# Attention without choice for four query tiles, places within the third product, and six of eight weight pieces behind the decode gathers

## The chip, the cores and the metric

The kernel runs on the 8 cores of one Trainium2 chip, one launch. Every core computes one sequence of the prompt group (2,048 tokens) and 16 of the 128 decode samples; the cores exchange nothing and share only the HBM. The metric is device time in microseconds of the slowest core. PE is the matmul engine, ACT, DVE and POOL the other three, SP the queue that only issues transfers; POOL also issues transfers, those that cast float32 to bfloat16 and the gathers among them.

## What is computed

One inference step of a trunk of two layers. Each layer projects the normed input with `w_in`, runs a convolution mixer, a pooling mixer and a sparse attention, and projects back with `w_out`. The attention is what the change touches:

```python
s = einsum('ntgrd,ncgd->ngrtc', qg, kc) * scale           # queries against compressed keys
p_c = masked_probs(s, cmp_end[None, :] <= pos[:, None])
imp = einsum('ngrtc,cs->ngts', p_c, overlap)              # share of every block of 64 keys
forced = (j == 0) | (j == cur) | (j == cur - 1)
score = where(j <= cur, where(forced, BIG, imp), -BIG)
_, idx = top_k(score, min(N_SEL, NS))                     # N_SEL = 8
# attention over the 8 chosen blocks, causal mask; another over a window of 256 keys;
# o = gate0 * o_compressed + gate1 * o_selected + gate2 * o_window
```

A query at position p has p // 64 + 1 blocks that it may choose from. Up to position 511, the end of the fourth tile of 128 queries, that is at most 8, so every one of them is chosen. For a decode sample the keys lie in paged caches (`cache_cmp`, `cache_slc`) of 2,048 rows a sample; all the compressed rows are read, and of the selected branch only the chosen blocks, by their places in the cache.

## The kernel before

Each layer has three parts with a barrier of all five engines behind the entry, phase C and the decode stage. **Phase A and B** (projection, mixers, keys, compression of the prompt's keys) end with `pe_b_second`. **Phase C** is the prompt's attention and output projection over `NT = 16` tiles of 128 queries. **The decode stage** is `pe_sample_cmp`, then `pe_sample_kv`, then `pe_sample_out`. The engines' programs are written out by hand and meet in semaphores; a wait holds all that stands behind it on its engine.

**Phase C.** `c_step` lists the uses of a PSUM ring of three banks, and PE, ACT and DVE all walk that list: `(qt,'c',g)` scores against the compressed keys (L1779), `'w'` and `'s'` scores of window and selected branch (L1793, L1798), `'n'` the transposed choice (L1783), `'o'` the transposed output (L1787), `'y'` the 16 matmuls of the output projection (L1812, not in the ring), `'d'` five small uses for the decode rows. ACT exponentiates c, w and s (L1890). PE multiplies by the values two or three uses later (`pe_c_values`, L1830 and L1843). A use may start when the use three places before it has been read (`pe_bank_free`). The compressed part of tile qt + 1 runs within the step of tile qt. DVE takes each compressed result (`dve_c_compressed`, L1908 to L1916; L1913 is the share of every block), chooses (`dve_c_choose`, L1931 to L1942: sum over heads, add a table, two MAX8, two comparisons that give 0 or -30000 per block), and PE transposes the outcome. ACT (L1883) and DVE (`dve_c_spread`, L1952) copy it beside the queries into `QA`, whose rows 64 to 95 and 0 to 31 meet a table in `KA` in the selected scores, so that blocks not chosen get -30000. POOL zeroes `QALL`, which holds `QA`, before each phase C. In DVE's order the spread copy of tile qt + 1 stands behind `dve_c_rows_sum` of tile qt - 1 (L2017).

**Decode stage.** `pe_sample_cmp` takes the 16 samples in groups G = 0 to 3. For each sample 32 transposes (L2163), evacuated alternately by ACT (L2260) and DVE (L2293) into `XT4`; per group 128 matmuls, the compression product (`pe_q_products`, L2182), then hidden values on ACT and DVE, and `pe_q_attend` of the group within the transposes of the next. The places of the selected blocks come in two halves of 8 samples. For the first half `dve_t_blocks` (nine operations, L2357 to L2374) and `dve_t_places` (L2382, L2385) stand on DVE, and `pe_t_places` (L2330) on PE, within the transposes of group 3. `pe_sample_kv` takes units u = 0 to 7 of two samples: transposes of gathered keys (L2408), scores, values (L2434), and for every second unit the window (L2446 on).

POOL issues all gathers and the weights of the next layer, in one order. `pool_gather` (L2099) moves 128 x 4096 elements to one of six buffers (seven in the compressed branch) and waits until the buffer's former content has been read. `pool_w_in` (L316) moves one eighth, a piece, of the next layer's `w_in` to `WINB`, whose room is shared with `XT4` and, from the third piece on, with other tiles of `pe_sample_cmp`; hence the waits for `(l,'u',3)`, the fourth product, and `(l,'pv',3)`, the end of the last `pe_q_attend`. Each unit of the loop in `pool_gathers` waits for the transposes of unit u, then issues gather u + 4, after odd units also a window (512 KB). In layer 1 there are no next weights.

Of the kernel before, what the change touches and what calls it, by code (L numbers as in the profile page):

```python
# [29 lines left out]
NG = 4  # L30
# [1607 lines left out]


ROWS_AT = 6  # L1640


def c_step(qt):

    now = 0 <= qt < NT
    win = [[(qt, 'w', g, kt) for kt in range(max(0, qt - 2), qt + 1)] if now else [] for g in range(2)]
    sel = [(qt, 's', g, kt) for g in range(2) for kt in range(qt + 1)] if now else []
    out = [(qt + 1, 'c', 0)] if qt + 1 < NT else []
    out += win[0] + win[1]
    if qt + 1 < NT:  # L1650
        out.append((qt + 1, 'c', 1))
    if qt > 0:
        out += sel[:4] + [(qt - 1, 'o')] + sel[4:6]
        rest = sel[6:]
        y = [(qt - 1, 'y', nb, mc) for nb in range(2) for mc in range(8)]
        each = max(1, -(-16 // max(1, len(rest))))
        while rest or y:
            out += y[:each] + rest[:1]
            y, rest = y[each:], rest[1:]
    else:  # L1660
        out += sel
    if qt + 1 < NT:
        out.append((qt + 1, 'n'))
    if ROWS_AT <= qt < ROWS_AT + 5:
        out.append((qt, 'd', qt - ROWS_AT))
    return out
# [97 lines left out]
def pe_c_use(e, P, l, u):  # L1764

    p = P.pe_c2
    qt, kind = u[0], u[1]
    b = P.PS[C_BANK[u]]
    pe_bank_free(e, P, l, u)
    if kind == 'd':  # L1770
        pe_c_rows(e, P, l, b, u[2])
        return
    if kind == 'c':
        g = u[2]
        nv = min(127, 8 * qt + 7)
        if qt == 0:
            e.wait_ge(P.dve_c.s, P.dve_c.at((l, ('kc', 'vc')[g])))
        e.wait_ge(P.q_load[qt % 3].s, P.q_load[qt % 3].at((l, qt)))
        e.matmul(b[0:nv, :], P.KC2[:, 0:nv], P.QZ[qt % 3][g].rearrange("p a b -> p (a b)"), start=True, stop=False)  # L1779
        i = e.matmul(b[0:nv, :], P.SHIFT[:, qt, 0:nv], P.CMREL4[:], start=False, stop=True)  # L1780
    elif kind == 'n':
        e.wait_ge(P.dve_c2.s, P.dve_c2.at((l, 'nsel', qt)))
        i = e.transpose(bfv(b)[:, 0:128], P.NSELT[qt % 2], P.identb[:])  # L1783
    elif kind == 'o':
        e.wait_ge(P.dve_c2.s, P.dve_c2.at((l, 'ob', qt)))
        for c in range(4):
            i = e.transpose(bfv(b)[:, c * 128:(c + 1) * 128], P.OB[qt % 2][:, c * 128:(c + 1) * 128], P.identb[:])  # L1787
    else:
        g, kt = u[2], u[3]
        keys = slice(kt * 128, (kt + 1) * 128)  # L1790
        mask = P.TRI4 if kt == qt else P.TRIU4 if kind == 'w' and kt == qt - 2 else None
        if kind == 'w':
            i = e.matmul(b[:], P.KT2[:, 1, keys], P.QZ[qt % 3][g].rearrange("p a b -> p (a b)"), start=True, stop=mask is None)  # L1793
        else:
            if kt == 0 and g == 0:
                e.wait_ge(P.act_c2.s, P.act_c2.at((l, 'n', qt)))
                e.wait_ge(P.dve_c2.s, P.dve_c2.at((l, 'n', qt)))
            i = e.matmul(b[:], P.KA[:, g, keys], P.QA[qt % 3][g].rearrange("p a b -> p (a b)"), start=True, stop=mask is None)  # L1798
        if mask is not None:
            i = e.matmul(b[:], P.identb[:], mask[:], start=False, stop=True)  # L1800
    i.then_inc(p.s, p.up((l, 'sc') + u))
# [91 lines left out]
def dve_c_compressed(e, P, l, qt, g):  # L1893

    if qt >= NT:
        return
    d = P.dve_c2
    if l == 0 and qt == 0 and g == 0:
        e.wait_ge(P.load_block.s, P.load_block.at('blocks'))
    pb = qt % 2  # L1900
    OACC = P.OACC[qt % 3]
    ZR = P.ZR[pb]
    COEF = P.COEF[pb]
    IMPH = P.IMPH[pb]
    e.wait_ge(P.pe_c2.s, P.pe_c2.at((l, 'pv', qt, 'c', g)))
    oc = P.PS[3][:, 0:388].rearrange("p (h x) -> p h x", h=4)
    hs = slice(g * 4, g * 4 + 4)
    e.tensor_scalar(ZR[:, 0, hs], oc[:, :, 64], 1e-30, None, ALU.max).then_inc(d.s, d.up())  # L1908
    e.wait_ge(d.s, d.k)
    e.reciprocal(ZR[:, 0, hs], ZR[:, 0, hs]).then_inc(d.s, d.up())  # L1910
    e.wait_ge(d.s, d.k)
    e.tensor_tensor(COEF[:, 0, hs], ZR[:, 0, hs], P.GT[:, qt, hs], ALU.mult).then_inc(d.s, d.up())
    e.tensor_tensor(IMPH[:, hs, :], oc[:, :, 65:97], ZR[:, 0, hs].unsqueeze(2).to_broadcast([128, 4, 32]),  # L1913
                    ALU.mult).then_inc(d.s, d.up())
    e.wait_ge(d.s, d.k)
    e.tensor_tensor(OACC[:, hs, :], oc[:, :, 0:64], COEF[:, 0, hs].unsqueeze(2).to_broadcast([128, 4, 64]),  # L1916
                    ALU.mult).then_inc(d.s, d.up((l, 'cmp', qt, g)))


def dve_c_choose(e, P, l, qt):  # L1920

    if qt >= NT:
        return
    d = P.dve_c2
    pb = qt % 2
# [6 lines left out]
    e.wait_ge(d.s, d.k)  # L1932
    e.tensor_tensor(IMP, IMP, P.ADDC[:, qt, :].unsqueeze(1).to_broadcast([128, 2, 32]), ALU.add).then_inc(d.s, d.up())
    e.wait_ge(d.s, d.k)
    if qt < 2:
        e.wait_ge(P.pool_c2.s, P.pool_c2.at(('zero', l)))
    for g in range(2):
        e.max(out=M8[:, g, :], in_=IMP[:, g, :]).then_inc(d.s, d.up())
# [4 lines left out]


def dve_c_spread(e, P, l, qt):
    if qt >= NT:
        return
    d = P.dve_c2
    u = (qt, 'n')
    e.wait_ge(P.pe_c2.s, P.pe_c2.at((l, 'sc') + u))  # L1950
    pn = bfv(P.PS[C_BANK[u]])
    e.tensor_copy(P.QA[qt % 3][1][0:32], pn[0:32, 0:128].unsqueeze(1).to_broadcast([32, 4, 128])).then_inc(d.s, d.up((l, 'n', qt)))  # L1952
# [156 lines left out]
def pool_gathers(e, P, l):  # L2109
# [4 lines left out]
        pool_gather(e, P, l, 1, u)  # L2114
    if l + 1 < DEPTH:
        e.wait_ge(P.pe_q.s, P.pe_q.at((l, 'u', NG - 1)))
        for kc in range(5):
            pool_w_in(e, P, l + 1, kc)
        e.wait_ge(P.pe_q.s, P.pe_q.at((l, 'pv', NG - 1)))
        for kc in range(5, 8):  # L2120
            pool_w_in(e, P, l + 1, kc)
    for u in range(NU):
        G = u // 2
# [8 lines left out]
            pool_window(e, P, l, G + 2)  # L2132
        if u + 4 < NU:
            pool_gather(e, P, l, 1, u + 4)

# [29 lines left out]
def pe_q_products(e, P, l, G):  # L2167
# [6 lines left out]
    if G > 0:  # L2174
        e.wait_ge(P.act_q.s, P.act_q.at((l, 'u2', G - 1, 1)))
    for c in range(32):
        j, r = divmod(c, 16)
        for kv in range(2):
            for g in range(2):
# [35 lines left out]
def pe_sample_cmp(e, P, l):  # L2215
    for G in range(NG):
        for s in range(4):
            pe_q_transposes(e, P, l, 4 * G + s)
            if s == 1 and G > 0:
                if G == 3:  # L2220
                    pe_t_places(e, P, l, 0)
                pe_q_attend(e, P, l, G - 1)
            if s == 2 and G == 2:
                pe_t_rows(e, P, l, 0)
            if s == 3 and G == 2:
                pe_t_shares(e, P, l, 0)
        pe_q_products(e, P, l, G)
# [58 lines left out]
def dve_sample_cmp(e, P, l):  # L2286
    d = P.dve_q
    for G in range(NG):
        for s in range(4):
# [3 lines left out]
                e.tensor_copy(P.XT4[:, j // 2, 8:16, s, :], bfv(P.PS[q_bank(n, j)])[:, 0:1024].rearrange("p (r c) -> p r c", r=8)).then_inc(d.s, d.up((l, 'xt', n, j)))  # L2293
            if s == 1 and G == 0:
                dve_sample_setup(e, P, l)
            if s == 0 and G == 3:
                dve_t_blocks(e, P, l, 0)
            if s == 1 and G == 3:
                dve_t_places(e, P, l, 0)
            if s == 1 and G > 0:  # L2300
                dve_q_keys(e, P, l, G - 1)
            if s == 1 and G == 2:
                dve_t_rows(e, P, l, 0)
            if s == 2 and G == 2:
                dve_t_shares(e, P, l, 0)
        dve_q_hidden(e, P, l, G)
    dve_q_keys(e, P, l, NG - 1)
    dve_t_rows(e, P, l, 1)
# [789 lines left out]
```

## Time and profile before

| | us |
|---|---|
| median of 3 timed runs | 1655.85 |
| lowest and highest of them | 1648.04, 1674.19 |
| the profiled execution, device time | 1646.45 |
| its span, slowest core (core 0) | 1645.0 |
| its spans over the 8 cores | 1625.4 to 1645.0 |
| PE busy | 1295.2 (79%) |
| ACT busy | 896.7 (55%) |
| DVE busy | 798.4 (49%) |
| POOL busy | 317.5 (19%) |

Of core 0, in the profile: phase C runs from about 333 to 640 in layer 0 and from about 1149 to 1458 in layer 1; the decode stages from 643 to about 854 and from 1462 to the end. Times are microseconds from the start of the span. In a timeline row stand start, duration, engine, line, operation, what is written from what, and in brackets the time that the engine stood idle before it and what ended that idle time. A busy PE isn't a PE at its peak; a share of the chain of waits says which engine the end waited for.

### The profile page before, as it was taken

How to read it: one execution, taken by the hardware profiler on the slowest of the kernel's cores; microseconds unless marked ns; L12 is line 12 of the kernel's file. 1: busy time of each engine (PE TensorE's matmuls, PEld its weight loads, DVE VectorE, ACT ScalarE, POOL GpSimd, SP SyncE). 2: the span in 40 equal slices, each digit the busy share in tenths (PEclk: the TensorE clock that was granted, in tenths of full speed). 3: DMA queues.
4: the chain of work that ended last, by engine and by line, in shares of the span. 5: the costliest groups of instructions: out<-in, count | busy, mean ns of one | idle time of the engine just before them, and what ended most of it. 6: DMA issues, size and time to landing. Idle time of an engine off the chain costs nothing.

```text
span 1645.0 us, 37130 instructions; the slowest of 8 cores (1625.4 to 1645.0 us)
## 1 busy us (share of the span) xinstructions
PE 1295.2 (79%) x11744; PEld 728.0 (44%) x11744; DVE 798.4 (49%) x2139; ACT 896.7 (55%) x1668; POOL 317.5 (19%) x460
## 2 busy tenths in 40 slices
PE   1588999859899997776256879998697999977665
PEld 0244454524455554564133434544243455545553
DVE  2254676556565533342034556765566654333432
ACT  2244665436688995443124545643466889944342
POOL 7423333400110001012013133333002100010110
PEclk9988999869999998877567999998699999978876
DMA  7933556524666643849923335456245656337473
GB/s 140 182 87 98 126 124 140 113 76 117 136 143 139 124 113 84 146 87 176 165 55 97 91 91 150 108 121 147 77 116 119 148 134 135 104 78 139 87 129 67
DMA packets 140291, 193.62 MB, mean 118 GB/s; under 512 B 49856, under 2 KB 115322, under 8 KB 133290
## 3 DMA queue, kind: packets, MB, share of 16 engines
q0 software_dynamic: 29888, 75.59, 28.2%
q1 hardware_dynamic: 110218, 115.67, 26.2%
q8 instruction: 104, 1.70, 0.4%
q14 instruction: 81, 0.66, 0.2%
HBM read 225.23 MB, written 51.31 MB: 168 GB/s over the span
## 4 chain that ended last, share of the span: by engine, by line
PE 60%; DVE 10%; DMA 9%; issue 8%; ACT 5%; POOL 3%; SPq 3%; DVEq 0%; another core or an unknown queue 0%; ACTq 0%; POOLq 0%
PE ps L783 11%; PE ps L1812 7%; PE ps L865 7%; PE ps L1843 6%; PE ps L1798 6%; PE ps L2182 4%; PE ps L2163 4%; DMA arena<-cache_win 3%; PE ps L1793 2%; PE ps L1800 2%; DMA arena<-cache_slc,arena 1%; PE ps L795 1%; PE ps L788 1%; DMA PW<-c_pw 1%; PE ps L1830 1%
## 5 line engine op out<-in xcount | busy, mean ns | idle before, releaser
L1890 ACT ACTIVATE arena<-ps 128x512 bf16<-128x512 f32 (+8 forms) x788 | 434.9, 597 | 100.3 <-PE ps L1843 45.5
L1843 PEld LDWEIGHTS ps<-VX,arena 128*128 128x128 bf16 x2896 | 164.2, 98 | 181.8 <-issue 128.3
L783 PE MATMUL ps<-arena 128*128 128x512 bf16 x896 | 209.7, 393 | 9.7 <-DVE arena L1182 5.0
L1843 PE MATMUL ps<-VX,arena 128*128 128x65 bf16 x2896 | 207.8, 195 | 8.0 <-ACT arena L1890 3.4
L1798 PE MATMUL ps<-arena,KA 128*128 128x512 bf16 x544 | 203.4, 379 | 0.1
L865 PE MATMUL ps<-arena 128*128 128x512 bf16 (+2 forms) x768 | 160.6, 368 | 20.4 <-SPq L242 9.6
L1812 PE MATMUL ps<-arena 128*128 128x512 bf16 x512 | 160.2, 386 | 4.7 <-DVE arena L2008 2.3
L783 PEld LDWEIGHTS ps<-arena 128*128 128x128 bf16 x896 | 88.2, 101 | 125.3 <-issue 34.6
L865 PEld LDWEIGHTS ps<-arena 128*128 128x128 bf16 x768 | 76.8, 101 | 98.2 <-issue 33.0
L2163 PE MATMUL ps<-identb,arena 128*128 128x128 bf16 x896 | 76.2, 257 | 32.3 <-ACT arena L2260 18.3
L2260 ACT COPY arena<-ps 128x1024 bf16<-128x1024 bf16 x64 | 63.6, 1011 | 65.4 <-PE ps L2163 65.0
L2163 PEld LDWEIGHTS ps<-identb,arena 128*128 128x128 bf16 x896 | 68.9, 118 | 39.8 <-issue 39.0
L1047 POOL TENSOR_TENSOR arena<-arena,nhalf 128x14 f32<-128x14 f32 x32 | 83.1, 2598 | 5.0 <-ACT VX L923 0.4
L1793 PE MATMUL ps<-arena,KT 128*128 128x512 bf16 x180 | 74.9, 417 | 10.5 <-DVE arena L1988 6.2
L1110 DVE SCALAR_TENSOR_TENSOR arena<-stage,arena 128x1024 bf16<-128x1024 f32 x32 | 41.3, 1292 | 74.1 <-POOL arena L1037 71.7
L2293 DVE COPY arena<-ps 128x1024 bf16<-128x1024 bf16 x64 | 43.7, 689 | 55.8 <-PE ps L2163 55.6
L2099 POOL DMA_INDIRECT arena<-cache_cmp,IDX x28 | 27.0, 965 | 217.2 <-PE ps L1843 132.4
L2182 PE MATMUL ps<-arena,stage 64*64 64x508 bf16 x1024 | 61.1, 395 | 8.2 <-DVE arena L2293 6.8
L1276 DVE TENSOR_REDUCE arena<-arena 128x14 f32<-128x896 f32 x32 | 34.7, 1085 | 49.9 <-ACT arena L914 49.8
L890 ACT ACTIVATE arena<-stage 128x1024 bf16<-128x1024 f32 x32 | 33.8, 1057 | 45.9 <-DMA stage<-xp 29.6
L1812 PEld LDWEIGHTS ps<-arena 128*128 128x128 bf16 x512 | 44.5, 98 | 31.5 <-issue 16.6
L1798 PEld LDWEIGHTS ps<-arena,KA 128*128 128x128 bf16 x544 | 52.6, 97 | 13.0
(368 smaller groups left out, 2114.2 us busy)
## 6 DMA issues: line engine op xcount, KB each, us to landing
stage<-xp SPq DMA_DIRECT2D x16, 512.0 KB, 7.8
arena<-qT_d SPq DMA_DIRECT2D x128, 64.0 KB
arena<-xp SPq DMA_DIRECT2D x16, 512.0 KB
x<-arena SPq DMA_DIRECT2D x16, 512.0 KB
stage<-x SPq DMA_DIRECT2D x16, 512.0 KB, 4.5
arena<-x SPq DMA_DIRECT2D x16, 512.0 KB
y_p<-arena SPq DMA_DIRECT2D x16, 512.0 KB
win_s<-cache_win SPq DMA_DIRECT2D x32, 255.0 KB, 4.0
```

Of the source, the lines that this page charges most:

```text
L783: i = e.matmul(ps[:, 0:BW], P.WINB[:, kc, c0:c0 + 128], HT[:, kc, :], start=kc == 0, stop=kc == 7)
L865: i = e.matmul(a_result(PS[1 + j], name), HT[:, kc, cols], a_columns(P, kc, name), start=kc == 0, stop=kc == 7)
L1047: e.tensor_tensor(HR, P.HV, P.nhalf[:, 0:1].to_broadcast([128, 14]), ALU.pow).then_inc(q.s, q.up((l, 'hr', t)))
L1793: i = e.matmul(b[:], P.KT2[:, 1, keys], P.QZ[qt % 3][g].rearrange("p a b -> p (a b)"), start=True, stop=mask is None)
L1798: i = e.matmul(b[:], P.KA[:, g, keys], P.QA[qt % 3][g].rearrange("p a b -> p (a b)"), start=True, stop=mask is None)
L1812: i = e.matmul(P.PS[6 + nb][:], P.MIXt[qt % 2][:, mc, :], P.WOUTB[:, mc, nb * 512:(nb + 1) * 512], start=mc == 0, stop=mc == 7)
L1843: i = e.matmul(bank[:, h4 * 65:(h4 + 1) * 65], pt[:, h4 * 128:(h4 + 1) * 128], P.VX[:, kt, 1 if kind == 'w' else 0, g, :], start=first and ...
L1890: e.activation(P.PT[C_PT[u]][0:rows, :], P.PS[C_BANK[u]][0:rows, :], AF.Exp, scale=0.125).then_inc(a.s, a.up((l, 'exp') + u))
L2163: i = e.transpose(ps[:, rr * 128:(rr + 1) * 128], P.AC[k][:, c0:c0 + 128], P.identb[:])
L2182: i = e.matmul(PS[2 + kv][og * 64:og * 64 + 64, 0:508].rearrange("p (s c) -> p s c", s=4), P.w1h[kv][pr, c, :], P.XT4[pr, kv, r, :, j:j + ...
L2260: e.copy(P.XT4[:, j // 2, 0:8, s, :], bfv(P.PS[q_bank(n, j)])[:, 0:1024].rearrange("p (r c) -> p r c", r=8)).then_inc(a.s, a.up((l, 'xt', ...
L2293: e.tensor_copy(P.XT4[:, j // 2, 8:16, s, :], bfv(P.PS[q_bank(n, j)])[:, 0:1024].rearrange("p (r c) -> p r c", r=8)).then_inc(d.s, d.up((l ...
```

## The change

Three edits.

1. For query tiles 0 to 3 nothing is chosen: no use `'n'` in the ring, no L1913, `dve_c_choose` or `dve_c_spread`, no wait of the first selected scores for them. `QA` keeps POOL's zeros. The wait for POOL's zeroed `NSELT` goes from tiles 0 and 1 to tiles 4 and 5. The banks of all later uses shift.
2. In the decode stage, the first half of the places: DVE does `dve_t_blocks` and `dve_t_places` right after the last evacuation of group 2, ahead of `dve_q_hidden` of that group; PE does `pe_t_places` within the third compression product, ahead of its 15th of 32 steps.
3. POOL issues pieces 0 and 1 of the next weights ahead of the loop over units, and pieces 2 to 7 within it, behind gather 6 (after unit 2).

```diff
+FIRST_CHOICE = 4
@@ c_step
-    if qt + 1 < NT:
+    if FIRST_CHOICE <= qt + 1 < NT:
         out.append((qt + 1, 'n'))
@@ pe_c_use
-            if kt == 0 and g == 0:
+            if kt == 0 and g == 0 and qt >= FIRST_CHOICE:
                 e.wait_ge(P.act_c2.s, P.act_c2.at((l, 'n', qt)))
                 e.wait_ge(P.dve_c2.s, P.dve_c2.at((l, 'n', qt)))
@@ dve_c_compressed
-    e.tensor_tensor(IMPH[:, hs, :], oc[:, :, 65:97], ZR[:, 0, hs].unsqueeze(2).to_broadcast([128, 4, 32]),
-                    ALU.mult).then_inc(d.s, d.up())
+    if qt >= FIRST_CHOICE:
+        e.tensor_tensor(IMPH[:, hs, :], oc[:, :, 65:97], ZR[:, 0, hs].unsqueeze(2).to_broadcast([128, 4, 32]),
+                        ALU.mult).then_inc(d.s, d.up())
@@ dve_c_choose
-    if qt >= NT:
+    if qt >= NT or qt < FIRST_CHOICE:
         return
...
-    if qt < 2:
+    if qt < FIRST_CHOICE + 2:
         e.wait_ge(P.pool_c2.s, P.pool_c2.at(('zero', l)))
@@ dve_c_spread
-    if qt >= NT:
+    if qt >= NT or qt < FIRST_CHOICE:
         return
@@ pool_gathers
         e.wait_ge(P.pe_q.s, P.pe_q.at((l, 'u', NG - 1)))
-        for kc in range(5):
-            pool_w_in(e, P, l + 1, kc)
-        e.wait_ge(P.pe_q.s, P.pe_q.at((l, 'pv', NG - 1)))
-        for kc in range(5, 8):
+        for kc in range(2):
             pool_w_in(e, P, l + 1, kc)
     for u in range(NU):
...
         if u + 4 < NU:
             pool_gather(e, P, l, 1, u + 4)
+        if u == 2 and l + 1 < DEPTH:
+            e.wait_ge(P.pe_q.s, P.pe_q.at((l, 'pv', NG - 1)))
+            for kc in range(2, 8):
+                pool_w_in(e, P, l + 1, kc)
@@ pe_q_products
     for c in range(32):
+        if G == 2 and c == 14:
+            pe_t_places(e, P, l, 0)
@@ pe_sample_cmp
             if s == 1 and G > 0:
-                if G == 3:
-                    pe_t_places(e, P, l, 0)
                 pe_q_attend(e, P, l, G - 1)
@@ dve_sample_cmp
-            if s == 0 and G == 3:
-                dve_t_blocks(e, P, l, 0)
-            if s == 1 and G == 3:
-                dve_t_places(e, P, l, 0)
...
+        if G == 2:
+            dve_t_blocks(e, P, l, 0)
+            dve_t_places(e, P, l, 0)
         dve_q_hidden(e, P, l, G)
```

## Rows read from the trace of the kernel before

**Rows 1.** The page's part 4: the chain of waits by engine.

```profile
PE 60%; DVE 10%; DMA 9%; issue 8%; ACT 5%; POOL 3%; SPq 3%; DVEq 0%; another core or an unknown queue 0%; ACTq 0%; POOLq 0%
```

**Rows 2.** Windows, phase C, layer 0: busy us by engine, PE clock, DMA share, GB/s.

```profile
340.00:360.00 20.00, 11.95 (x60) 4.14 (x60) 11.48 (x42) 7.46 (x13) 0.00 (x0) 0.59 0.23 62
360.00:380.00 20.00, 17.69 (x142) 8.38 (x141) 13.62 (x46) 11.44 (x21) 0.00 (x0) 0.97 0.28 79
```

**Rows 3.** Timeline of PE, phase C of layer 0, its waits in tiles 0 to 3.

```profile
342.58 0.27 PE L1783 MATMUL ps<-identb,arena 128*128 128x128 bf16 x1 [3.67 <-DVE arena L1942]
...
353.80 0.26 PE L1783 MATMUL ps<-identb,arena 128*128 128x128 bf16 x1 [5.11 <-DVE arena L1942]
...
370.27 0.38 PE L1793 MATMUL ps<-arena,KT 128*128 128x512 bf16 x1 [1.22 <-DVE arena L1988]
...
383.73 0.38 PE L1793 MATMUL ps<-arena,KT 128*128 128x512 bf16 x1 [1.00 <-DVE arena L1988]
```

**Rows 4.** Line L1783, all of it: idle time before it, both layers.

```profile
  DVE arena L1942: 17.4, 4
```

**Rows 5.** Timeline of PE, phase C of layer 1, the bank waits.

```profile
1186.40 0.38 PE L1793 MATMUL ps<-arena,KT 128*128 128x512 bf16 x1 [1.58 <-DVE arena L1988]
...
1200.98 0.38 PE L1793 MATMUL ps<-arena,KT 128*128 128x512 bf16 x1 [0.74 <-DVE arena L1988]
```

**Rows 6.** Chain in order of time: start, duration, what; the compression products.

```profile
685.44 7.12 PE ps L2182 x128
...
709.86 7.12 PE ps L2182 x128
...
740.35 7.12 PE ps L2182 x128
...
1530.55 7.12 PE ps L2182 x128
...
1560.90 7.12 PE ps L2182 x128
```

**Rows 7.** Timeline of DVE, decode stage of layer 0: first, last of blocks; the place.

```profile
723.41 0.17 DVE L2357 TENSOR_TENSOR arena<-ps,arena 32x33 f32<-32x33 f32 x1
...
726.44 0.28 DVE L2374 TENSOR_TENSOR arena<-arena 32x128 f32<-32x128 f32 x1
...
728.10 0.23 DVE L2385 TENSOR_SCALAR arena<-arena 128x4 int32<-128x4 f32 x1
```

**Rows 8.** Timeline of POOL, same stage: selected gathers 0 and 4.

```profile
729.09 0.94 POOL L2099 DMA_INDIRECT arena<-cache_slc,arena  x1 [26.24 <-DVE arena L2385]
...
764.74 1.02 POOL L2099 DMA_INDIRECT arena<-cache_slc,arena  x1 [5.49 <-DVE arena L2385]
```

**Rows 9.** Windows of 10 us, same stage, columns as in rows 2.

```profile
720.00:730.00 10.00, 5.18 (x51) 4.66 (x51) 7.98 (x21) 4.71 (x7) 0.92 (x1) 0.81 0.01 2
...
740.00:750.00 10.00, 7.10 (x128) 4.48 (x128) 0.78 (x2) 2.39 (x5) 1.98 (x4) 1.00 1.02 152
...
820.00:830.00 10.00, 8.62 (x91) 7.23 (x89) 1.38 (x2) 3.90 (x7) 0.47 (x3) 0.57 1.04 176
830.00:840.00 10.00, 6.85 (x98) 5.95 (x98) 2.11 (x10) 4.05 (x11) 0.17 (x1) 0.77 0.03 7
```

**Rows 10.** Timeline of PE, same stage: transposes of units 4 and 7.

```profile
807.43 1.86 PE L2408 MATMUL ps<-identb,arena 128*128 128x128 bf16 x16 [31.91 <-DMA arena<-cache_slc,arena]
...
832.43 1.86 PE L2408 MATMUL ps<-identb,arena 128*128 128x128 bf16 x16 [1.04 <-ACT arena L2520]
```

**Rows 11.** Timeline of DVE, phase C of layer 0: the choice, and its spread copy.

```profile
365.38 0.59 DVE L1931 TENSOR_REDUCE arena<-arena 128x64 f32<-128x256 f32 x1
...
366.81 0.39 DVE L1942 TENSOR_SCALAR arena<-arena 128x32 bf16<-128x32 f32 x2
...
369.72 0.41 DVE L1952 COPY arena<-ps 32x512 bf16<-32x512 bf16 x1
```

**Rows 12.** Transfers of the decode stage, 640:870: the weight pieces, us to landing.

```profile
arena<-w_in POOLq DMA_DIRECT2D x8, 774.0 KB, 36.4
```

## The prediction

> **What bounds the kernel now.** I read the chain of waits first, by engine: PE holds 60% of it, DVE 10%, DMA transfers 9%, "issue" 8% [rows 1]. So an edit pays only where PE stands idle on that chain. I looked for such idle time around the edited lines, in three places.
>
> First, the opening of phase C. The windows view has PE busy for 11.95 of 20 us at a granted clock of 0.59 in 340:360, and 17.69 us at 0.97 in the next 20 [rows 2]: the first two query tiles run slowly, partly on the 1.2 GHz level. PE's timeline says why. The transpose of the choice (L1783) starts after 3.67 us of idling for tile 0 and 5.11 us for tile 1, each time for DVE L1942, the last operation of the choice [rows 3]. For tiles 2 and 3 the transpose comes without a wait, but three uses later PE waits 1.22 and 1.00 us for its PSUM bank, which DVE's spread copy (L1952) frees late, as that copy stands behind the sum of the output rows [rows 3]. (The releaser printed, L1988, is DVE's neighbour of it.) Layer 1 repeats it: the four long waits of both layers are 17.4 us [rows 4], the two bank waits there 1.58 and 0.74 us [rows 5].
>
> Second, the decode stage of layer 0. The third compression product ends at 716.98 (709.86 + 7.12), the fourth starts at 740.35: 23.4 us between them, where the group before took 17.3 (685.44 + 7.12 to 709.86) [rows 6]. The difference is the work on places: DVE's chain from 723.41 to 726.72 stands between two evacuations, PE waits at the place product, and the place itself is ready at 728.33 [rows 7]. Only then does POOL issue the first selected gather, 729.09 [rows 8]. The DMA engines stood at 0.01 in 720:730 and then at 1.00 or over in each of nine windows from 740:750 to 820:830; after that 0.03 [rows 9]. PE meanwhile waited 31.91 us for gather 4 [rows 10]. This stretch is set by the transfers, and its end by when they begin and how well they follow on each other, not by PE.
>
> Third, the decode stage of layer 1: no weights there, but the same detour, 1537.67 to 1560.90, or 23.2 us [rows 6].
>
> **Part 1: no choice for tiles 0 to 3.** Per layer this takes away 4 transposes on PE, 4 spread copies on ACT and 4 on DVE, 8 share products (L1913) and 24 instructions of the choice, plus PE's waits for them. The choice takes DVE 1.7 us a tile (L1931 at 365.38 to the end of L1942 at 367.20) and the spread copy 0.41 [rows 11], so DVE gets back over 2 us a tile. On PE: 17.4 us of long waits [rows 4], 1.22 + 1.00 + 1.58 + 0.74 = 4.5 us of bank waits [rows 3, 5], and 8 transposes at 0.26 = 2.1 us [rows 3]: 24 us, or 12 a layer. Would the next wait take over? Next in line on DVE stand the compressed, window and selected sums of the same tile. In 340:360 DVE is busy 11.48 us [rows 2]; two choices and two spread copies are 2 x (1.8 + 0.41) = 4.4 of it, which leaves 7.1 us of work for a stretch that shrinks by 3.67 + 5.11 + 0.5 to 10.7 us. DVE would be two thirds full: not the limit, though now and then late. In tiles 2 and 3 PE is busy 17.69 of 20 us [rows 2], and what goes there is only the bank waits. The wait before the choice of tile 4 stays as it is. Bounds: 14, if a third of the long waits and the first 3.67 (the table load of ACT and the landing of the next queries lie there) pass to DVE or to loads; 31, if the higher clock is also reached earlier: PE's 11.95 busy us at 0.59 would be 4.9 fewer at full clock [rows 2], and I grant 3.5 of them a layer. I take 24, the sum of the rows, since DVE's load leaves room for it.
>
> The Trainium skill ("TensorE: Matmul & The Clock Gate", section "What's actually happening") has the slow clock as the resting state, which activity lifts; by it the gain would lie above 24, towards 31.
>
> **Part 2: places within the third product.** The chain now starts when DVE's last copy is done, at about 709.9, since the product waits for that copy too. It lasts 3.3 us [rows 7]: ready at 713.2. PE reaches its 14th of 32 steps at 709.86 + 7.12 x 14/32 = 713.0, so it hardly waits; with the small product I put half a us on PE. With DVE's two last operations the place stands at about 714.2. POOL issued 0.8 us after it [rows 7, 8]: 715, 14 us earlier. (Gathers 2 and 3 reuse buffers that the transposes of samples 12 and 13 read; at 17.3 us for a group of four these are over near 721 and 726, while gathers 0 and 1, an estimated 6.2 us each, are still on their way.) Behind it the fourth group needs about 18 us and not 23.3: 5 off, 0.5 given back to the product, so 4.5 us in layer 1, where every later gather hangs on PE's pace. Bounds 2 to 6.
>
> **Part 3: six pieces behind the gathers.** Pieces 0 and 1 still wait for the fourth product. Pieces 2 to 7 come after gather 6 and ahead of window 3 and gather 7, which POOL issues behind them. Bytes do not change: 8 gathers of 1.05 MB, 8 pieces of 0.79 [rows 12], 2 windows and 2 loads of x of 0.52 each, 16.8 MB in the 99 us from 731 to 830, or 170 GB/s. So the order moves PE's wait from gather 4 to window 3 and gather 7, and by itself takes nothing from the end. What counts is the earlier start, 14 us, less the holes: the first four gathers are done near 742, pieces 0 and 1 come at 743; these and the x loads (2.6 MB, 15.5 us) end near 759, and gather 4, issued at 764.74 before [rows 8], comes 5 us earlier at 759.7 and moves from 761. Holes of 3 to 4 us, so the end of transfers goes from 830 to about 820. The last unit's transposes started at 832.43, 1.0 us of that for ACT [rows 10], which is gone with PE otherwise done: 821.5. That is 10.5 us off layer 0's decode stage, layer 1's share of part 2 included. Bounds: 4.5 (only PE's detour) and 14. The pieces are down near 812, some 60 us ahead of layer 1's first products, so their delay costs nothing; with no such cover each would cost 4.6 us.
>
> On order, the Trainium skill ("DMA: Bandwidth & Descriptors", section "Two DMAs through the same engine are not ordered") says descriptors of one queue start in order; by it gather 7 can't pass the pieces, and the reorder alone gives 0 and not 28 us (six pieces at 4.6). Rows 9 and 10 agree: gather 4 landed behind all eight pieces.
>
> **Sum.** 24 + 10.5 + 4.5 = 39 us off the profiled execution's 1646.45: 1607.5. All three timed runs lie above that execution (1648.04 to 1674.19, median 1655.85, 0.6% over it), so I say 1609.
>
> **The rivals.**
> B, the waits come back. DVE's remaining chain, or the loads of queries, hold PE in tiles 0 and 1, and part 1 gives 12 rather than 24: 1621. For it: DVE is busy 11.48 of 20 us in the slow stretch [rows 2]. Against it: its longest block of work there is the choice itself.
> C, the transfers end no sooner. POOL's list is in one row, and the queue runs dry between the short blocks it now gets; part 3 keeps only the 4.5 or less: 1615; with no gain at all there, 1619.
> D, the clock is lifted sooner: 31 for part 1, 1601.
> E, slower, by the clock alone. Long idling turns into many short waits, and PE stays on the 1.2 GHz level through tiles 1 to 3. A tile there takes 13.5 us (370.27 to 383.73), 12.5 without its wait [rows 3], and would take as much again: six tiles in two layers are 75 us, 1682. It decides from 39/12.5 = 3.1 such tiles on. Against it: tiles 2 and 3 already run with short waits, at a clock of 0.97 [rows 2].
> The same page of the Trainium skill (section "A second HAM failure mode: psum-queue depth-cycling") tells of a kernel whose short idling between groups makes the clock swing.
> F, nothing comes of it: PE's idle time is refilled everywhere by work off the listed rows, 1645 to 1650.
>
> **Chances.** Forecast 0.60 (own range 1597 to 1619), B 0.13, C 0.10, D 0.09, E 0.03, F 0.05. 2% is 33 us, about what a measurement of this kernel can tell from no change; the forecast is 6 us beyond that. Faster by over 2%: 0.52 of the forecast's 0.60, D's 0.09, 0.07 of B and C: 0.68. Within 2%: 0.29. Slower: 0.03. For 8 in 10 the range goes from D to B and past it: 1594 to 1630.
>
> **What would show it.** L1783 with 24 instructions and no wait in tiles 0 and 1; the window from 340 at a higher busy share; the first selected gather about 14 us after the start of the third product's neighbour steps, that is within it or just behind it; DMA share near 1 from there, ending about 10 us sooner; no wait of PE for gather 4 but one for window 3 or gather 7; the fourth product 18 to 19 us behind the third in both layers. I am wrong if PE's idle time reappears at L1830 or L1843 in tiles 0 to 2 with DVE as releaser, if the DMA share has holes over 5 us, or if layer 1's first products wait for weights.

## The result and the profile after

| | before | after |
|---|---|---|
| median of the timed runs, us | 1665.02 (4 runs) | 1610.30 (4 runs) |
| lowest and highest | 1648.04, 1729.85 | 1608.36, 1613.90 |
| profiled execution, device time | 1646.45 | 1610.27 |
| its spans over the 8 cores | 1625.4 to 1645.0 | 1589.5 to 1608.6 |

The ratio is 0.975, with a 95% interval of 0.970 to 0.980: faster. In some executions, above all on the machine of the later experiments, one die ran slower than the other; the ratios leave these out and the medians don't, so stages are compared below wherever a ratio is wide.

The table that the rest rests on is worked out from PE's timeline of each core and is a mean over the eight. "Opening" is phase C from its first scores to the first matmul of tile 0's output projection, "phase C" all of it up to the first decode transpose, "decode" from there to the last matmul of the samples' output, "units" from the transposes of unit 0 to those of unit 7, "entry" from the end of decode of layer 0 to phase C of layer 1.

| us | opening 0, 1 | phase C 0, 1 | decode 0 | units 0 | entry | decode 1 |
|---|---|---|---|---|---|---|
| before | 30.7, 31.0 | 310.3, 312.6 | 208.0 | 76.3 | 294.4 | 177.5 |
| after | 20.0, 20.3 | 297.2, 299.0 | 202.2 | 73.4 | 295.5 | 172.2 |
| gain | 10.7, 10.7 | 13.1, 13.6 | 5.8 | 2.9 | -1.1 | 5.3 |

13.1 + 13.6 + 5.8 + 5.3 = 37.8 us; the two profiled executions differ by 36.2. A second profile of the changed kernel has 201.2 for decode 0 and 294.5 for the entry, so a difference of 1 us in one stage says little. The slowest core is now core 3 and was core 0, and each fence shows that one. The page's part 4 of the changed kernel, the chain by engine, against [rows 1]:

```profile
PE 60%; DMA 9%; DVE 9%; issue 8%; ACT 7%; POOL 3%; SPq 3%; DVEq 0%; ACTq 0%; POOLq 0%
```

The shares hardly moved. One has to go to the stages. Windows of phase C, layer 0, changed kernel, against [rows 2]:

```profile
340.00:360.00 20.00, 16.62 (x128) 7.53 (x128) 13.75 (x47) 10.04 (x18) 0.00 (x0) 0.90 0.33 81
360.00:380.00 20.00, 19.07 (x168) 9.16 (x165) 12.22 (x39) 13.34 (x25) 0.00 (x0) 1.00 0.46 145
```

PE is busy 16.62 us where it was busy 11.95, at a granted clock of 0.90 and not 0.59. The transposes of the choice (L1784 now) come 24 times, in the view by line, and no wait stands before them, against 17.4 us in [rows 4]:

```profile
L1784 PE MATMUL ps<-identb,arena x24: 216/217/220, 382.1 to 1394.3; 128*128 128x128 bf16 x24
  issue: 0.2, 1
```

PE's timeline of the same stretch, in place of [rows 3]: what it waits for now.

```profile
340.52 0.48 PE L1831 MATMUL ps<-VCX,arena 15*128 15x97 bf16 x4 [0.53 <-DVE arena L1918]
...
346.83 0.33 PE L1831 MATMUL ps<-VCX,arena 23*128 23x97 bf16 x4 [0.85 <-DVE arena L1990]
...
351.00 0.33 PE L1831 MATMUL ps<-VCX,arena 23*128 23x97 bf16 x4 [1.32 <-DVE arena L1968]
...
353.42 3.61 PE L1813 MATMUL ps<-arena 128*128 128x512 bf16 x16 [0.48 <-DVE arena L1909]
```

Short waits remain, 4.9 us of them from 333 to 357, of which 3.7 are for DVE. How full DVE is there, in a window:

```profile
343.00:355.00 12.00, 9.25 (x83) 4.53 (x82) 8.96 (x32) 6.76 (x12) 0.00 (x0) 0.96 0.32 87
```

That is 8.96 of 12 us, but in DVE's timeline its 32 operations follow on each other with gaps of some 0.1 us, and from 343.46 to 355 none of them shows a wait for another engine. DVE has no room left in this stretch.

**The decode stage of layer 0.** The third product starts at 696.75 in the changed kernel and at 709.86 before [rows 6]; times behind it are compared from there. POOL's timeline, changed kernel, in place of [rows 8]: gather 0, pieces 0 and 1, gather 4, the six pieces, window 3, gather 7.

```profile
701.67 0.94 POOL L2101 DMA_INDIRECT arena<-cache_slc,arena  x1 [12.13 <-DVE arena L2387]
...
731.95 1.14 POOL L316 DMA_DIRECT2D arena<-w_in  x2 [15.39 <-PE ps L2187]
...
748.52 1.02 POOL L2101 DMA_INDIRECT arena<-cache_slc,arena  x1 [5.56 <-DVE arena L2387]
...
755.38 3.30 POOL L316 DMA_DIRECT2D arena<-w_in  x6
...
760.62 0.90 POOL L2107 DMA_DIRECT2D arena<-cache_win  x1 [1.77 <-PE ps L2421]
761.79 1.01 POOL L2101 DMA_INDIRECT arena<-cache_slc,arena  x1 [0.27 <-issue]
```

Gather 0 is issued 4.9 us behind the product's start where it was 19.2 (729.09 - 709.86): 14.3 us earlier. Gather 4 is issued 51.8 us behind it, before 54.9. Windows of the same stage, against [rows 9], first of 10 us:

```profile
720.00:730.00 10.00, 8.23 (x144) 5.59 (x145) 2.07 (x3) 2.37 (x3) 0.00 (x0) 1.00 0.87 167
730.00:740.00 10.00, 4.25 (x47) 2.85 (x43) 4.31 (x8) 3.75 (x7) 1.14 (x2) 0.83 0.64 168
740.00:750.00 10.00, 8.75 (x110) 7.65 (x109) 4.94 (x19) 4.48 (x8) 1.63 (x5) 0.50 0.48 99
750.00:760.00 10.00, 6.62 (x104) 5.66 (x102) 2.52 (x9) 5.70 (x12) 6.56 (x12) 0.84 0.87 125
...
800.00:810.00 10.00, 1.01 (x8) 0.77 (x8) 0.00 (x0) 0.34 (x1) 0.13 (x1) 0.50 1.11 188
810.00:820.00 10.00, 6.41 (x87) 5.52 (x88) 2.00 (x8) 4.35 (x11) 0.17 (x1) 0.58 0.09 20
```

and of 2 us, in which the holes can be measured:

```profile
728.00:730.00 2.00, 1.46 (x32) 0.70 (x24) 0.00 (x0) 0.00 (x0) 0.00 (x0) 1.00 0.35 70
730.00:732.00 2.00, 1.37 (x24) 0.49 (x20) 0.00 (x0) 0.47 (x1) 0.05 (x1) 1.00 0.00 0
732.00:734.00 2.00, 0.00 (x0) 0.00 (x0) 0.69 (x1) 2.00 (x5) 1.09 (x2) 1.00 0.19 49
734.00:736.00 2.00, 0.31 (x1) 0.10 (x1) 1.73 (x3) 1.08 (x2) 0.00 (x0) 1.00 0.99 363
...
744.00:746.00 2.00, 2.00 (x37) 1.99 (x38) 1.35 (x5) 1.22 (x5) 0.00 (x0) 0.50 0.29 59
746.00:748.00 2.00, 2.00 (x18) 1.78 (x16) 0.99 (x3) 1.24 (x2) 0.00 (x0) 0.50 0.00 0
748.00:750.00 2.00, 2.00 (x37) 1.62 (x36) 0.00 (x0) 0.00 (x0) 1.33 (x3) 0.50 0.03 8
```

The next to last figure is the DMA share. The engines stand from about 728.7 to 733.6 and from about 744.6 to 751.0: two holes, 4.9 and 6.4 us, 11.3 in all. (In 750:752 the share is 0.52, all of it in the second half.) Between them flow the two pieces and the two loads of x, 2.6 MB in 11.0 us. The DMA view of 733:745 tells them apart, POOL's two pieces in q0 and SP's two loads in q1: packets, MB, share of the 16 engines.

```profile
q0 software_dynamic: 284, 1.58, 67.6%
q1 hardware_dynamic: 288, 1.05, 24.7%
```

The transfers end near 811, 114 us behind the third product's start, before 120. PE's timeline, against [rows 10]: the transposes of window 3, and those of unit 7.

```profile
808.56 1.01 PE L2448 MATMUL ps<-identb,arena 128*128 128x128 bf16 x8 [27.13 <-DMA arena<-cache_win]
813.40 1.86 PE L2410 MATMUL ps<-identb,arena 128*128 128x128 bf16 x16 [1.67 <-ACT arena L2522]
```

The wait for gather 4 (31.91) is gone and one of 27.13 for window 3 has come, which POOL issued behind the six pieces. On order the Trainium skill ("DMA: Bandwidth & Descriptors", section "Two DMAs through the same engine are not ordered") says that within one queue of one DMA engine descriptors start in order; these rows agree.

### The profile page after: what moved, and what is told of

Same layout as the page of the kernel before. It is cut to its first block, busy times and chain, and to the rows that moved or that the text cites. A ratio compares the mean times of both kernels' runs of the same rounds, so it can differ in the third digit from the quotient of the medians.

```text
span 1608.6 us, 36946 instructions; the slowest of 8 cores (1589.5 to 1608.6 us)
## 1 busy us (share of the span) xinstructions
PE 1276.8 (79%) x11736; PEld 717.9 (45%) x11736; DVE 781.0 (49%) x2067; ACT 890.2 (55%) x1660; POOL 313.6 (19%) x460
## 4 chain that ended last, share of the span: by engine, by line
PE 60%; DMA 9%; DVE 9%; issue 8%; ACT 7%; POOL 3%; SPq 3%; DVEq 0%; ACTq 0%; POOLq 0%
PE ps L783 11%; PE ps L1813 7%; PE ps L865 7%; PE ps L1844 6%; PE ps L1799 6%; PE ps L2187 4%; PE ps L2166 4%; DMA arena<-cache_win 3%; PE ps L1801 2%; PE ps L1794 2%; DMA qT_d<-arena 2%; DMA arena<-cache_slc,arena 1%; ACT arena L1891 1%; PE ps L788 1%; DMA arena<-g_k 1%
## 5 line engine op out<-in xcount | busy, mean ns | idle before, releaser
L783 PE MATMUL ps<-arena 128*128 128x512 bf16 x896 | 208.0, 391 | 10.6 <-ACT arena L993 5.6
L2166 PE MATMUL ps<-identb,arena 128*128 128x128 bf16 x896 | 70.5, 246 | 30.6 <-ACT arena L2263 18.2
L2166 PEld LDWEIGHTS ps<-identb,arena 128*128 128x128 bf16 x896 | 64.2, 113 | 37.3 <-issue 36.7
L2019 DVE TENSOR_TENSOR arena<-arena,ps 128x512 f32<-128x512 f32 x64 | 42.9, 683 | 34.6 <-PE ps L1813 34.3
```

The lines of the kernel that those rows point to most:

```text
L783: i = e.matmul(ps[:, 0:BW], P.WINB[:, kc, c0:c0 + 128], HT[:, kc, :], start=kc == 0, stop=kc == 7)
L2166: i = e.transpose(ps[:, rr * 128:(rr + 1) * 128], P.AC[k][:, c0:c0 + 128], P.identb[:])
```

## The experiments

**Each part by itself**, made from the changed kernel by undoing the others. Part 1 alone:

```diff
 # parts 2 and 3 as in the kernel before
+FIRST_CHOICE = 4
```

> The kernel before with part 1 alone (no choice for tiles 0 to 3, both layers). Theory: the 24 us of the prediction's row sum are PE's own waits, so this alone is 24 to 28 us faster than before; from the first scores of phase C to the first matmul of tile 0's output projection it takes 20 to 21 us and not 31, in both layers, and the decode stages keep their length (207 us in layer 0, 177 in layer 1, mean of the eight cores). Rival B: DVE's other work takes the waits' place, 12 us or less.

1614.36 us median against 1645.83 of before beside it, ratio 0.9786 (0.976 to 0.981). Openings 20.0 and 20.1; phase C 13.4 and 14.6 us shorter, 28.0 together; decode stages 208.0 and 175.9, the first as before. So phase C's gain is part 1's alone, and the waits of PE did not come back at half their size.

Part 2 alone:

```diff
 # in pe_q_products
+        if G == 2 and c == 14:
+            pe_t_places(e, P, l, 0)
 # in dve_sample_cmp, ahead of dve_q_hidden
+        if G == 2:
+            dve_t_blocks(e, P, l, 0)
+            dve_t_places(e, P, l, 0)
```

> The kernel before with part 2 alone (places within the third product; choice and order of the pieces as before). Theory: in layer 0 the transfers start 14 us earlier and, with five pieces ready behind the first four gathers and three more soon after, leave no hole, so the decode stage there is 11 to 13 us shorter, more than the 5 us that it is in the changed kernel with its new order; in layer 1 it is 5 to 6 us shorter: 16 to 19 us in all. Rival: the transfers of this stage can't be drawn forward by more than the changed kernel shows, whatever the order; then 5 us in layer 0 and 11 in all.

1630.47, ratio 0.989 (0.987 to 0.992). Decode 196.9 and 172.8: 11.1 and 4.7 us less, the first at the low end of what was expected, the second and the total (15.4 us by the medians) a little under it. PE's wait in layer 0 is still for gather 4, behind all eight pieces, in PE's timeline of this kernel:

```profile
795.09 1.86 PE L2409 MATMUL ps<-identb,arena 128*128 128x128 bf16 x16 [23.87 <-DMA arena<-cache_slc,arena]
```

Part 3 alone:

```diff
-        for kc in range(5):
+        for kc in range(2):
...
+        if u == 2 and l + 1 < DEPTH:
+            e.wait_ge(P.pe_q.s, P.pe_q.at((l, 'pv', NG - 1)))
+            for kc in range(2, 8):
+                pool_w_in(e, P, l + 1, kc)
```

> The kernel before with part 3 alone (two pieces ahead of the loop, six behind gather 6; choice and places as before). Theory: the transfers start as late as before and the same bytes are moved, so layer 0's decode stage ends when it did, within 2 us either way, and PE's long wait moves from gather 4 to window 3; the total is within 3 us of before. Rival: the reorder itself brings gain because gathers come first, 5 us or more faster. Second rival: it costs 5 us or more, by holes between the short blocks.

1647.39, ratio 0.9996 (0.997 to 1.003), decode of layer 0 207.3 against 208.0. The wait only changes its name, in PE's timeline of this kernel:

```profile
822.18 1.01 PE L2449 MATMUL ps<-identb,arena 128*128 128x128 bf16 x8 [27.97 <-DMA arena<-cache_win]
```

**The changed kernel without part 3**: pieces in the old order, parts 1 and 2 in.

> The changed kernel without part 3 (all eight pieces in their old place, ahead of gather 4; parts 1 and 2 kept). Theory: the two pieces of the changed kernel leave the DMA engines idle for 5 to 6 us ahead of gather 4; with five and three pieces there that hole is filled, so this is 5 to 7 us faster than the changed kernel (1603 to 1605 where that one has 1610), and about 42 us faster than before, all of it in layer 0's decode stage. Rival: the new order is worth something or nothing, and this is as fast as the changed kernel or slower.

1602.03, ratio 0.972 (0.969 to 0.975), which the interval of the changed kernel (0.970 to 0.980) overlaps; the stage tells them apart. Decode of layer 0 takes 196.4 us against 202.2 with part 3. Part 3 is worth nothing by itself and costs 5.8 us beside part 2. Windows of this kernel; its third product starts at 693.19, 3.6 us ahead of the changed kernel's:

```profile
720.00:730.00 10.00, 7.28 (x128) 4.25 (x128) 0.72 (x2) 2.27 (x4) 1.86 (x4) 1.00 0.50 102
730.00:740.00 10.00, 5.80 (x44) 4.66 (x44) 6.01 (x18) 3.40 (x6) 2.78 (x7) 0.66 1.00 210
740.00:750.00 10.00, 9.03 (x122) 7.93 (x122) 3.35 (x9) 5.03 (x13) 3.45 (x6) 0.66 1.03 163
```

The first hole is there too (0.50); the second isn't, since pieces 2 to 7 fill the time until gather 4. Transfers end near 801, 108 us behind the third product: 12 sooner than before, not 6.

**Pieces further back or further ahead.** Six behind gather 7 (first beside other kernels, then again with the changed kernel beside it), and four ahead with four behind gather 6:

```diff
 # a_behind7, a_behind7_again
-        if u == 2 and l + 1 < DEPTH:
+        if u == 3 and l + 1 < DEPTH:
 # a_four_first
-        for kc in range(2):
+        for kc in range(4):
...
-            for kc in range(2, 8):
+            for kc in range(4, 8):
```

> The changed kernel with the six pieces behind gather 7 and not gather 6 (they are issued after unit 3's window 3 and gather 7). Theory: in the changed kernel window 3 and gather 7 stand in one queue behind 28 us of pieces, and PE waits 27 us for window 3; here that wait goes, units 0 to 7 of layer 0 take 44 to 47 us (43.5 in layer 1, where there are no pieces) and not 73.4, and the pieces, down 25 us before layer 1's products need them, cost nothing: 26 to 29 us faster than the changed kernel, 1582 to 1585 where that one has 1610. Rival 1: the pieces then are late for layer 1, and the entry of layer 1 and its phase A give back 10 us or more. Rival 2: the transfers of one queue are not served in order of issue, so their place changes nothing.

> The six pieces behind gather 7, once more, since the machine was disturbed in its first run (its profile has 177.0 us for layer 0's decode stage, 25 less than the changed kernel, and 299.4 us and not 295.5 from there to phase C of layer 1). Theory: the 25 us show in the total, less 2 to 4 us that the last pieces take from the loads of layer 1's entry: 21 to 24 us faster than the changed kernel, 0.960 to 0.963 of before. Rival: phase A of layer 1 gives back 10 us or more, 0.970 or worse.

> The changed kernel itself, as the measure for the next two on the same chip. Both theories: 0.975 of before, as at first; layer 0's decode stage 202 us in the mean of the cores.

Six behind gather 7: 1609.38 and again 1589.52, ratios 0.961 (0.953 to 0.969) and 0.963 (0.955 to 0.971), against 0.977 (0.965 to 0.989; 1629.88) for the changed kernel beside the second. Decode of layer 0 is 177.0 and 177.5 against 201.2: some 24 us. The entry of layer 1 takes 299.4 both times, against 294.5: 4.9 are given back. PE's timeline of the second, the two rows that stood at 27.13 and 1.67:

```profile
777.05 0.92 PE L2448 MATMUL ps<-identb,arena 128*128 128x128 bf16 x8 [2.76 <-DMA arena<-cache_win]
783.78 1.44 PE L2410 MATMUL ps<-identb,arena 128*128 128x128 bf16 x12 [3.66 <-DMA arena<-cache_slc,arena]
```

> The changed kernel with four pieces ahead of the loop and four behind gather 6. Theory: two pieces more fill the hole ahead of gather 4, the bytes stay the same, and the end of the transfers comes 5 us sooner: layer 0's decode stage 196 to 198 us and not 202.2, 4 to 6 us faster than the changed kernel in all. Rival: what is moved ahead of gather 4 holds the units back by as much, 0.

Ratio 0.979 (0.969 to 0.990; median 1638.21), too wide to place it against the changed kernel. By stages decode of layer 0 is 197.2, 5.0 less than 202.2: the second hole is filled, as without part 3.

All eight behind gather 7:

```diff
-    if l + 1 < DEPTH:
-        e.wait_ge(P.pe_q.s, P.pe_q.at((l, 'u', NG - 1)))
-        for kc in range(2):
-            pool_w_in(e, P, l + 1, kc)
...
-        if u == 2 and l + 1 < DEPTH:
+        if u == 3 and l + 1 < DEPTH:
...
-            for kc in range(2, 8):
+            for kc in range(8):
```

> The changed kernel with all eight pieces behind gather 7, none ahead of the loop. Theory: the queue is free for gather 4, but units 0 to 7 are then at PE's own pace already and gain at most 3 us (44 and not 47); the pieces start at the same time as the six do and are down 9 us later, near the first product of layer 1, so that entry and phase A give back 4 to 10 us: 0 to 8 us slower than with six behind and two ahead. Rival: the margin is wide enough, and it is as fast or up to 3 us faster.

1621.71, ratio 0.969 (0.957 to 0.980). Decode of layer 0 175.5, only 2.0 below six behind, and the entry of layer 1 takes 310.0, 10.6 more (4 to 10 were expected). What is given back is seen in ACT's timeline, at its first work of layer 1: here, with eight behind gather 7,

```profile
822.36 1.05 ACT L396 ACTIVATE arena<-arena 16x1024 bf16<-16x1024 f32 x1 [25.47 <-POOLq L242]
```

with six behind it,

```profile
811.63 1.06 ACT L396 ACTIVATE arena<-arena 16x1024 bf16<-16x1024 f32 x1 [17.11 <-POOLq L242]
```

and in the changed kernel:

```profile
835.18 1.05 ACT L396 ACTIVATE arena<-arena 16x1024 bf16<-16x1024 f32 x1 [10.96 <-SPq L242]
```

L242 is the barrier, where each engine drains and then waits for the four others. In the changed kernel SP comes last, behind the stage's last store (834.64). In the other two POOL does, though its last instruction of the stage (a MEMSET at 788.06 and 785.77) was long done. Windows of 1 us, the kernel with eight behind:

```profile
817.00:818.00 1.00, 0.00 (x0) 0.00 (x0) 0.00 (x0) 0.00 (x0) 0.00 (x0) 0.50 0.73 149
...
820.00:821.00 1.00, 0.00 (x0) 0.00 (x0) 0.00 (x0) 0.00 (x0) 0.00 (x0) 0.50 0.03 6
821.00:822.00 1.00, 0.00 (x0) 0.00 (x0) 0.00 (x0) 0.00 (x0) 0.00 (x0) 0.50 0.00 0
```

Its transfers end near 821, POOL leaves the barrier's drain at 822.3; with six behind, 810 and 811.6. How long SP waits at the barrier for POOL, in the view of SP's waits from 780 to 850, with eight behind and then with six:

```profile
SPq L243 <- POOLq L242: 14.7, 1, 14.7
SPq L243 <- POOLq L242: 5.1, 1, 5.1
```

This is about what the entries are longer by, 15.5 and 4.9. Behind the barrier SP issues `w_norm` (822.34 and 811.62), which DVE L468 and then PE L541 wait for.

**Three ahead, five behind gather 7**, against six behind:

```diff
-        for kc in range(2):
+        for kc in range(3):
...
-            for kc in range(2, 8):
+            for kc in range(3, 8):
```

> The kernel with pieces 2 to 7 behind gather 7, but with three pieces ahead of the loop and five behind gather 7. It tests two readings at once. Reading 1: between the end of pieces 0 and 1 with the two loads of x and the first data of gather 4 the DMA engines stood still for 4 to 5 us (windows of 2 us of the changed kernel and of the one with six pieces behind gather 7), so a third piece, about 4.6 us, fits there at no cost: the stretch from the first transposes of unit 0 to those of unit 7 stays within 1 us of 47.4, decode stage of layer 0 within 1 us of 177.5. The rival: the piece delays gather 4 by its whole length, and the stage is longer by 3 to 5 us. Reading 2: the barrier behind the stage is left by POOL only when its own transfers have ended, so the entry of layer 1 pays for transfers that outlast the stage; with one piece less behind gather 7 the transfers end near 803 instead of 807 on that kernel's clock, before the stage's end, and the stretch from the end of the decode stage of layer 0 to phase C of layer 1 goes from 299.4 back to 295 to 296. If the time given back had another cause (the transfers slowing the entry's own loads, say), it would stay at 298 to 300. Both readings together: about 3.5 us less than six behind gather 7, near 1586 undisturbed. ACT's first instruction of layer 1's entry (L396) should then name SP as the one released last, as in the changed kernel, and no longer POOL.

1599.30 median, 1581.95 at best, ratio 0.968 (0.959 to 0.977); the medians can't tell it from six behind. Units take 47.1 us, decode of layer 0 177.5, both unchanged, so the third piece did fit into the hole at no cost: in 742:744, where the share with six behind was 0.03, it is 0.95. The entry takes 296.4 against 299.4, so 3.0 of the 4.9 us come back; the size is loose, since the entry is anything from 293.8 to 297.2 in the kernels whose pieces end early. One part of the expectation missed: ACT is still released by POOL (808.87 on core 2, the store issued at 806.75). The traffic falls to a share of 0.18 by 804 and trickles on until about 807; some of the 16 engines may have carried the last pieces longer than I had counted.

**Is DVE the limit of part 1?** DVE computes shares and choice for tiles 0 to 3 as before, and nobody reads them; PE's and ACT's work stays that of the changed kernel:

```diff
-    if qt >= FIRST_CHOICE:
+    if qt >= 0:
         e.tensor_tensor(IMPH[:, hs, :], ...
@@ dve_c_choose
-    if qt >= NT or qt < FIRST_CHOICE:
+    if qt >= NT:
...
-    if qt < FIRST_CHOICE + 2:
+    if qt < 2:
```

> The changed kernel, but for tiles 0 to 3 DVE still computes the shares and the choice (over 2 us a tile); nobody reads it, PE transposes nothing and nothing is copied. Theory: the gain of part 1 is PE's waiting, not DVE's work; DVE is two thirds full there, so this costs at most 1.5 us a layer, 0 to 3 us in all. Rival: once PE no longer waits, DVE sets the pace in tiles 0 and 1, and its 4 us come back in each layer: from the first scores to the output projection of tile 0 it takes 24 us and not 20, 8 us slower in all.

Ratio 0.980 (0.971 to 0.989; median 1626.02). Openings 24.0 and 23.9 where the changed kernel has 20.0 and 20.3: DVE's work, which nothing waits for, costs about 4 us a layer, as the rival in the expectation had it. PE's timeline of this kernel, with the two waits that answer to 0.85 and 1.32 above:

```profile
340.72 0.33 PE L1831 MATMUL ps<-VCX,arena 23*128 23x97 bf16 x4 [1.51 <-DVE arena L1918]
...
346.88 0.33 PE L1831 MATMUL ps<-VCX,arena 23*128 23x97 bf16 x4 [3.30 <-DVE arena L1968]
```

**Choice from tile 2 on.**

```diff
-FIRST_CHOICE = 4
+FIRST_CHOICE = 2
```

> The changed kernel with no choice for tiles 0 and 1 only (the limit is 2 and not 4). Theory: the two long waits of each layer stay away, the bank waits of tiles 2 and 3 and their transposes come back: from the first scores to the output projection of tile 0 still 20 us, the rest of phase C 277.2 and 278.7 us longer by 2 to 3 each, 4 to 6 us slower than the changed kernel. Rival: the choice of tiles 2 and 3 costs nothing, since PE isn't stopped for long there: within 2 us.

Ratio 0.980 (0.968 to 0.991; median 1638.75). Openings 20.3 both: they belong to tiles 0 and 1. The rest of phase C is 4.6 and 1.9 us longer, 6.5 together (2 to 3 each were expected). So of part 1's 26.7 us some 20 come from tiles 0 and 1 and 6.5 from tiles 2 and 3.

## Why the prediction was right or wrong

The total was close, 1609 said and 1610.3 measured, well inside 1594 to 1630. Its terms were not: 24 + 10.5 + 4.5 = 39 was said, 26.7 + 5.8 + 5.3 = 37.8 measured, and the largest error, in the decode stage of layer 0, was for the most part hidden by two of the other sign. That the total came so close was luck in this.

**Part 1, 24 said, 26.7 measured.** That the waits of [rows 3 to 5] are PE's own and go: shown by part 1 alone (28.0). The step that failed is "DVE would be two thirds full: not the limit". By the average it is about as full as said, 13.75 of 20 us, but in tiles 0 and 1 it has no room: from 343 to 355 it waits for nobody, and PE waits for it. The run with DVE's choice put back shows it too. It puts back two choices of 1.8 us and four share products, which lengthen DVE's chain by some 0.2 each: 4.4 us. By the prediction's 7.1 of 10.7 us there were 3.6 us of room, so they should have cost 0.8; they cost 4. As a cost in the changed kernel the step is small: 3.7 us of waits for DVE in the opening of layer 0, where the kernel before had 2.5 (1.70, 0.36 and 0.48) beside those for the choice. So of the signs of being wrong one came true in small: 3.2 us of idle time stand before L1831, the former L1830, with DVE as releaser. What made up for it is the clock, which the sum left out and its bound took in: 0.59 became 0.90 in 340:360. Behind its wait of 5.11 us PE was on the lower level again, and a 128x512 product took 0.58 us at 356.39; in the changed kernel they take 0.38 or 0.39 from 344.38 on. The Trainium skill ("TensorE: Matmul & The Clock Gate", section "What's actually happening") has the slow clock as a resting state that activity lifts; the windows agree, and the gain lies between 24 and 31, nearer to 24. Rival E, the slow clock in tiles 1 to 3, did not come: 1.00 in 360:380.

**Part 2.** Gather 0 was to come 14 us earlier, and came 14.3. The fourth product was to start 4.5 us sooner behind the third; from start to start it is 29.4 before and 26.3 after, 3.1 sooner, in the mean of the cores. The half us for the third product was right: with the places in it, it runs from 696.75 to 704.31, or 7.6 us in place of 7.12. The group behind it takes 19.2 us to the fourth product (723.53) and not 18; why is not placed. Layer 1 gained 5.3 all the same, and the eleven kernels that have part 2 lie between 3.5 and 5.7. Of the 5.3, 3.0 lie between the third and the fourth product, and 1.6 between the second and the third (26.1 and 24.5); the kernel with part 1 alone has these 1.6 too (24.6, its stage 175.9), so they are not part 2's. Where they come from is open.

**Part 3, the step that failed: "holes of 3 to 4 us, so the end of transfers goes from 830 to about 820".** The holes are 11.3 us, so the end came 6 us sooner in place of 10, and decode of layer 0 fell by 5.8 in place of 10.5. (A start 14.3 us earlier less 11.3 us of holes would be 3 us; the other 3 were made up within the stretch, where is not placed.) The second hole is also over the 5 us that the prediction named as a sign of being wrong. Three of its pieces can be laid beside the trace, each counted from the start of the third product. Gathers 0 to 3 done: said 32.1, measured 32. Pieces 0 and 1 flowing: said 33.1, measured 36.9, as the fourth product came later and the first data some 1.7 us after the issue. Gather 4 issued: said 49.8, measured 51.8. What made the second hole is the time of the transfers between: "2.6 MB, 15.5 us" took 11.0, so the queue ran dry 6.4 us ahead of gather 4's first data and not 2. The 170 GB/s behind it is the mean of a stretch in which nearly all is cast from float32 to bfloat16, and counts bytes written. The x loads aren't cast. In the DMA view of 733:745 the pieces take 67.6% of 12 us, 8.1 us for 1.58 MB or 195 GB/s, and the x loads 24.7%, 3.0 us for 1.05 MB or 354 GB/s. As a cast transfer reads two bytes for each that it writes, the two are nearly alike in bytes read, 390 and 354: the prediction had the x loads at twice their time. The rest of the error is that the pieces began 3.8 us later than said, and gather 4 was issued 2.0 later.

The claim beside it, that the order by itself takes nothing, holds for the kernel before (0.9996) and fails for the one that was forecast: once the places are early, the pieces are what fills the time until gather 4, and to take them away costs 5.8 us. The 10.5 us that were said for both are near what part 2 gives without part 3 (11.1, beside part 1 11.6). Rival C ("the queue runs dry between the short blocks it now gets") had the mechanism, and for this stage the size: 4.5 or less was to be left, 5.8 is. Its 1615 less the 2.7 and 0.8 us that part 1 and layer 1 gave beyond their terms is 1611.5; the number of the forecast was met by rival C's mechanism in this stage.

**The cover of the late pieces** was read rightly, if a little long: layer 1's entry is 1.1 us longer, within what it varies by between kernels, and no product of layer 1 waited for weights. The transfers, pieces included, end near 811, 44 us ahead of layer 1's first products at 855.43, where 60 were said. With six or eight behind gather 7 the entry does pay, 4.9 and 15.5 us against 294.5, through the barrier and not through the weights.

**A correction.** The description of the kernel has the room of `WINB` shared "from the third piece on". It is from the sixth on: the kernel before issues five pieces before it waits for `(l,'pv',3)`. No number hangs on it.

**Better than both kernels**: pieces 2 to 7 behind gather 7, 0.963 (0.955 to 0.971) of the time of before, and by stages up to 3 us more with a third piece ahead, which no median confirms.

## What to carry to other kernels

Where one queue carries both what is needed now and what is needed later, the later part belongs behind the last urgent transfer, except for as much of it as fits into the holes; and the holes are measured in windows of 2 us, not of 10. Two edits that each shift a queue don't add: work out the timeline of the queue with both in. When PE's wait is taken away, look for the next chain that it waits for link by link, even on an engine that is only two thirds busy: short operations in a row can leave it no room.

## What had not been expected of the hardware

- An engine's drain at a barrier seems to last until the transfers that it issued have ended: POOL left it 1.3 to 1.9 us after the last traffic in three kernels (821 and 822.3, 810 and 811.6, about 807 and 808.9), up to 34 us after its last instruction. It was read from the traces, and no run took the transfers away by themselves. The doses fit it: entries of 310.0, 299.4 and 296.4 with eight, six and five pieces behind gather 7, of which the last lies within the spread of the kernels with none there (293.8 to 297.2).
- Loads that aren't cast show nearly twice the GB/s of those that are, through the same 16 engines: 363 GB/s in 734:736 at a share of 0.99, while the stretches of gathers and weights in 800:810 show 188 at a share of 1.11. The figures count bytes written; counted in bytes read, float32 both times, 188 would be 376.
